# Residual and attention transposes in groups of eight, scale rows by transposes, 328 columns in the third projection

## The chip, the cores and the metric

The kernel runs on one core of one Trainium2 chip, in one launch. The metric is the device time in microseconds (us), the median of several runs. TensorE (PE) multiplies and transposes, VectorE (DVE) and ScalarE (ACT) work on tiles between SBUF and PSUM, GpSimd (POOL) does some elementwise work, and SyncE (SP) starts the weight transfers.

## The reference

Two stacks of transformer layers follow each other, on one sequence of 256 tokens with 1024 features, all in fp32. The first stack has one layer: a gated feed-forward of width 2816, a double mixer (banded attention with relative bias, and attention over the keys that an indexer picks), and a second gated feed-forward. The second has four layers of mixer and squared-ReLU feed-forward of width 4096; the mixers are stick-breaking attention, a short convolution, gated linear attention, and stick-breaking attention again.

```
h = rmsnorm(x, n2_g);  qa,ka,va,qb,kb,vb,qi,ki,wi,ga,gb = split(h @ w_in)
qb, kb, qi, ki = partial_rope(...)            # ki: one head of 64
merged = sigmoid(ga) * (mixer_a(qa,ka,va) @ w_a) + sigmoid(gb) * (mixer_b(qb,kb,vb,qi,ki,wi) @ w_b)
x = x + merged @ w_out
for i in range(4):                             # the second stack
    h = h + rms_norm(mixer(rms_norm(h)));  h = h + rms_norm(square(relu(rms_norm(h) @ w_up)) @ w_down)
```

## The kernel before

**Tiles.** The 256 tokens are two tiles of 128 (`t` is 0 or 1). The residual `x` lies in SBUF with tokens on the partitions. Every projection needs it turned, with features on the partitions. A transpose of a 128x128 block on TensorE does that, into PSUM; ScalarE copies the result as a rounded high part (`xhi`), VectorE subtracts to get the low part (`xlo`).

**Three products for one.** Weights come in parts of 128x2048, `raw`. ScalarE makes the high part `whi`, VectorE the low part `wlo`. Each fp32 product is three matmuls in a faster format: high x high, high x low, low x high (`split_mm`). One k step is one 128-row slice of features, hence three matmuls; eight k steps fill one job (a token tile times 512 columns, one PSUM bank).

**Stages.** A `bound` stage updates the residual and turns it, in four half turns (`turn_half(s, t, half)`, four transposes each, then a semaphore that ScalarE's copy waits for). They are placed between matmuls of the stage before and of the stage after: the two halves of tile 0 among the last matmuls of a feed-forward or of an output projection (`x_at`, and the `(1, 1) and k in (...)` lines), the two halves of tile 1 in the second job of the next stage (`turns_tile1`, at k steps 4 and 6). Each engine runs its own program in the order written; TensorE's order between the projections of a mixer is written in tables (`ab_between`, `sb_between`, `conv_between`, `gla_between`), which say at which job `j`, tile `t` and k step a piece of the mixer stands. `ab_turn`, `sb_turn`, `conv_turn` and `gla_turn` turn 256 columns of queries or keys: four transposes.

**Third projection of the first mixer.** Its first three jobs are queries, indexer queries, and a narrow one: keys `kb` (128 columns), the indexer key `ki` (64) twice, values `vb` (128), indexer weights `wi` (8), in all 392 columns. ScalarE's `evac` copies each job from PSUM to `proj`, scaled by the row's norm. GpSimd then applies the rotation (`rope_done`), for which the first four turns of that mixer wait.

**Scale rows.** In the squared feed-forward, hidden units lie on the partitions, so the norm of each token is needed as a row: `rows_of_scales` multiplies a broadcast column of `stat` with the identity. `gla_low` does the same for 96 partitions.

Of the kernel before, what the change touches and what calls it, by code (L numbers as in the profile page):

```python
# [41 lines left out]
C_SMALL, SMALL = C_KB, C_WI + 8 - C_KB  # L42
# [227 lines left out]
def build(nc, x_in, w_parts, gains, first_in, const_in, suffix_in, bias_line, conv_w, gla_low, gla_up, gla_b, out):  # L270
    STAGES, TOTAL = stage_list()

    with ExitStack() as ctx:
# [401 lines left out]
        def _(act):  # L675
# [127 lines left out]
            def lin(s):  # L803
# [4 lines left out]
                def evac(j, t):  # L808
# [4 lines left out]
                    width = job_width(mix, j)  # L813
                    ins = nc.scalar.activation(proj[:, t, j * BANK:j * BANK + width], ps[:, bank, 0:width], ACT.Copy,
                                               scale=stat[:, RS, ROW_NORM + t:ROW_NORM + t + 1])
# [1281 lines left out]
        def _(pe):  # L2097
# [41 lines left out]
            def first_jobs(s, bank_of, parts_of):  # L2139
# [24 lines left out]
            def ffn(s, gated):  # L2164
# [139 lines left out]
                x_at = {}  # L2304
# [8 lines left out]
                def after_tile1(i, j, kk):  # L2313
                    if (i, j, kk) in x_at:
                        turn_half(nxt, 0, x_at[i, j, kk])
# [39 lines left out]
            def ab_between(s, j, t, k):  # L2355
# [4 lines left out]
                elif at == (4, 1, 1):  # L2360
                    ab_turn(s, 1)
                    ab_turn(s, 2)
                elif at == (4, 1, 2):
# [11 lines left out]
                elif at == (7, 0, 0):  # L2375
                    ab_turn(s, 6)
                elif at == (7, 0, 1):
# [110 lines left out]
            def ab_tail(s, mix, out):  # L2488
# [38 lines left out]
                def rows(t, c, ks):  # L2527
                    for k in ks:
# [7 lines left out]
                        if (t, c) == (1, 1) and k in (2, 4):  # L2536
                            turn_half(nxt, 0, k // 2 - 1)
# [94 lines left out]
            def sb_between(s, j, t, k):  # L2632

                at = (j, t, k)
                if at == (2, 1, 3):
                    sb_turn(s, 0)
                elif at == (2, 1, 7):
# [5 lines left out]
                elif at == (4, 0, 1):  # L2643
                    sb_turn(s, 3)
                elif at == (4, 0, 3):
# [33 lines left out]
            def sb_out(s, mix):  # L2679
# [3 lines left out]
                def rows(t, c, ks):  # L2683
                    for k in ks:
# [5 lines left out]
                        if (t, c) == (1, 1) and k in (4, 6):  # L2690
                            turn_half(nxt, 0, k // 2 - 2)
# [54 lines left out]
            def conv_between(s, j, t, k):  # L2746

                at = (j, t, k)
                if at == (3, 0, 5):
                    conv_turn(s, 0)  # L2750
                elif at == (3, 0, 7):
                    conv_turn(s, 1)
                elif at == (4, 0, 5):
# [301 lines left out]
```

## Time and profile before

| | before |
|---|---|
| median of 3 runs | 1742.85 us (1742.76 to 1743.29) |
| the profiled execution | 1742.8 us |
| its span, first to last instruction | 1740.7 us |
| TensorE busy | 1725.8 us, 99% |
| VectorE, ScalarE, GpSimd busy | 1184.8, 1041.0, 145.8 us |
| mean granted TensorE clock | 0.999 |
| HBM read | 308.05 MB, 178 GB/s |

A row of a timeline gives the start in the span, the time that it lasts, engine, line, operation, output and inputs, and how many instructions it merges. Matmuls overlap: each lasts longer than the distance to the next start. The view of windows gives, for a stretch, TensorE's busy time, in brackets the number of instructions that touch the stretch, then the granted clock, the DMA share and GB/s.

### The profile page before, as it was taken

The page shows a single profiled execution, that of the slowest core. Times are in us where ns is not written, and L with a number is a line of the kernel's source. Part 1 is how long each engine was busy: PE and PEld are TensorE (multiplying, and loading weights), DVE is VectorE, ACT ScalarE, POOL GpSimd, SP SyncE. Part 2 cuts the span into 40 slices and gives each one's busy share as a digit, 9 for nine tenths or more (in the row PEclk, how much of TensorE's full clock was granted, in tenths as well). Part 3 has the DMA queues.
Part 4 walks back from the last instruction along what each step waited for, and adds up shares of the span by engine and source line. Part 5 has one row for each costly group of instructions (what it writes and reads, how often), then busy time and mean ns, then how long its engine had stood idle before and what let it go on. Part 6 is the DMA issues. An engine that isn't in the chain of part 4 may idle for free. (4 is left out here: it accounts for less than half of the span.)

```text
span 1740.7 us, 22543 instructions
## 1 busy us (share of the span) xinstructions
PE 1725.8 (99%) x8569; PEld 1425.7 (82%) x8569; DVE 1184.8 (68%) x1677; ACT 1041.0 (60%) x1653; POOL 145.8 (8%) x121
## 2 busy tenths in 40 slices
PE   8999999999999999999999999999999999999998
PEld 7888887788888877888888888887888888778887
DVE  6756567677666777766577766588776657777664
ACT  7755567757565766644475644477664447666542
POOL 0000011200000010211000111002021100102110
PEclk9999999999999999999999999999999999999999
DMA  8555454255554533555444555453455555326552
GB/s 322 200 183 196 154 210 146 97 194 197 190 194 157 218 121 122 205 187 184 186 185 170 213 186 190 170 205 146 157 203 185 184 186 187 129 114 216 186 191 73
DMA packets 44987, 310.55 MB, mean 178 GB/s; under 512 B 5232, under 2 KB 5616, under 8 KB 8400
## 3 DMA queue, kind: packets, MB, share of 16 engines
q1 hardware_dynamic: 44464, 307.96, 48.4%
q8 instruction: 68, 1.11, 0.3%
q0 software_dynamic: 272, 1.05, 0.2%
q14 instruction: 39, 0.32, 0.1%
q10 hardware_dynamic: 144, 0.11, 0.0%
HBM read 308.05 MB, written 1.05 MB: 178 GB/s over the span
## 5 line engine op out<-in xcount | busy, mean ns | idle before, releaser
L1282 DVE SCALAR_TENSOR_TENSOR wlo<-raw,first,whi 128x512 fp32r<-128x512 f32 x704 | 501.9, 775 | 120.3 <-ACT whi L695 119.8
L695 ACT ACTIVATE whi<-raw,first 128x512 fp32r<-128x512 f32 x704 | 449.6, 714 | 100.7 <-PE ps L2113 85.8
L2111 PE MATMUL ps<-whi,xs 128*128 128x512 f32 (+1 forms) x1184 | 475.9, 402 | 1.7 <-DVE wlo L1282 1.6
L2113 PE MATMUL ps<-whi,xs 128*128 128x512 f32 (+1 forms) x1184 | 461.8, 390 | 0.0
L2112 PE MATMUL ps<-wlo,xs 128*128 128x512 f32 (+1 forms) x1184 | 460.7, 389 | 0.0
L1279 DVE TENSOR_TENSOR wlo<-raw,whi 128x2048 fp32r<-128x2048 f32 x110 | 251.5, 2307 | 68.1 <-ACT whi L690 68.1
L2111 PE MATMUL ps<-whi,hhi 128*128 128x512 f32 x720 | 282.9, 393 | 0.4 <-DVE hlo L1410 0.4
L2113 PE MATMUL ps<-whi,hlo 128*128 128x512 f32 x720 | 280.8, 390 | 0.0
L2112 PE MATMUL ps<-wlo,hhi 128*128 128x512 f32 x720 | 280.5, 390 | 0.0
L2200 PE MATMUL ps<-xs,whi 128*128 128x512 f32 x768 | 273.4, 400 | 0.0
L2111 PEld LDWEIGHTS ps<-whi,xs 128*128 128x128 f32 x1184 | 222.4, 188 | 49.3 <-issue 4.1
L2113 PEld LDWEIGHTS ps<-whi,xs 128*128 128x128 f32 x1184 | 222.2, 188 | 47.2
L2112 PEld LDWEIGHTS ps<-wlo,xs 128*128 128x128 f32 x1184 | 222.8, 188 | 40.4
L690 ACT ACTIVATE whi<-raw 128x2048 fp32r<-128x2048 f32 x110 | 209.6, 1912 | 72.8 <-PE ps L2113 63.8
L2202 PE MATMUL ps<-xs,wlo 128*128 128x256 f32 x768 | 215.7, 281 | 0.0
L2200 PEld LDWEIGHTS ps<-xs,whi 128*128 128x128 f32 x768 | 144.3, 188 | 35.1
L2111 PEld LDWEIGHTS ps<-whi,hhi 128*128 128x128 f32 x720 | 135.2, 188 | 29.2 <-DVE hlo L1410 0.8
L2113 PEld LDWEIGHTS ps<-whi,hlo 128*128 128x128 f32 x720 | 135.1, 188 | 29.2
L2112 PEld LDWEIGHTS ps<-wlo,hhi 128*128 128x128 f32 x720 | 135.3, 188 | 27.1
L2202 PEld LDWEIGHTS ps<-xs,wlo 128*128 128x128 f32 x768 | 145.1, 189 | 0.8
L753 ACT ACTIVATE arena<-ps 128x512 f32<-128x512 f32 x48 | 28.7, 598 | 150.0 <-PE ps L2202 150.0
L1428 DVE TENSOR_TENSOR arena<-ps,arena 128x512 f32<-128x512 f32 x48 | 33.1, 691 | 113.8 <-ACT arena L753 113.8
(235 smaller groups left out, 1319.6 us busy)
## 6 DMA issues: line engine op xcount, KB each, us to landing
raw<-in_w_parts SPq DMA_DIRECT2D x285, 1024.0 KB, 4.8
gain<-in_gains SPq DMA_DIRECT2D x10, 512.0 KB, 6.3
x<-in_x SPq DMA_DIRECT2D x2, 512.0 KB, 6.6
raw<-in_w_parts SPq DMA_DIRECT2D x2, 512.0 KB, 6.1
arena<-in_bias_line POOLq DMA_DIRECT2D x1, 1024.0 KB, 11.6
out<-x SPq DMA_DIRECT2D x4, 256.0 KB, 2.0
const<-in_const_in SPq DMA_DIRECT2D x1, 288.0 KB, 13.4
wup<-in_gla_up SPq DMA_DIRECT2D x1, 192.0 KB, 12.4
```

Of the source, the lines that this page charges most:

```text
L690: nc.scalar.activation(whi[n % HIS][:], raw[n % LOS][:], ACT.Copy).then_inc(hi_ready, 1)
L695: nc.scalar.activation(whi[n % HIS][:, cols], raw[n % LOS][:, cols], ACT.Copy, scale=gcol[:, COLUMNS[n] + kk:COLUMNS[n] + kk + 1]).then_in ...
L753: nc.scalar.activation(LOWER[u], turned_banks(u, 1), ACT.Copy).then_inc(tcopy_ready, 1)
L1279: nc.vector.tensor_tensor(lo[:], whole[:], hi[:].bitcast(F32), ALU.subtract).then_inc(lo_ready, 1)
L1282: nc.vector.scalar_tensor_tensor(out=lo[:, cols], in0=whole[:, cols], scalar=gcol[:, COLUMNS[n] + kk:COLUMNS[n] + kk + 1], in1=hi[:, cols] ...
L1428: nc.vector.tensor_tensor(LOWER[u], turned_banks(u, 0), LOWER[u], ALU.add).then_inc(tsum_ready, 1)
L2111: nc.tensor.matmul(out_ap, a_hi, wh, start=first, stop=False)
L2112: nc.tensor.matmul(out_ap, a_hi, wl, start=False, stop=False)
L2113: return nc.tensor.matmul(out_ap, a_lo, wh, start=False, stop=last)
L2200: nc.tensor.matmul(ps[:, 4 + m, :], whi[n % HIS][:, cols], xs[:, k, :, :].rearrange("p h n -> p (h n)"), start=(k == 0), stop=False)
L2202: ins = nc.tensor.matmul(ps[:, 4 + m, 0:SEQ], wlo[n % LOS][:, cols], xhi[:, k, :], start=False, stop=(k == KT - 1))
```

## The change

1. **Residual.** Both halves of a tile are turned at one place, eight transposes in a row. Tile 1 at k step 4 (4 and 6 before); tile 0 at the first of its two places in the feed-forwards, and at the k step between its two places in the output projections.
2. **Mixers.** Turns that stood one to three k steps apart are joined in pairs; one group in the first mixer grows to twelve.
3. **Scale rows.** The matmul of the broadcast column with the identity becomes a transpose of the broadcast column.
4. **Third projection.** The indexer key stands once in the weights: 328 columns. ScalarE's copy writes it twice, in three pieces.

```diff
-C_SMALL, SMALL = C_KB, C_WI + 8 - C_KB
+C_SMALL, SMALL = C_KB, 128 + 64 + 128 + 8
...
-                    width = job_width(mix, j)
-                    ins = nc.scalar.activation(proj[:, t, j * BANK:j * BANK + width], ps[:, bank, 0:width], ACT.Copy,
-                                               scale=stat[:, RS, ROW_NORM + t:ROW_NORM + t + 1])
+                    if job_width(mix, j) == SMALL:
+                        pieces = ((C_KB, 0, 192), (C_KI + 64, 128, 64), (C_VB, 192, 136))
+                    else:
+                        pieces = ((j * BANK, 0, BANK),)
+                    for column, at, width in pieces:
+                        ins = nc.scalar.activation(proj[:, t, column:column + width], ps[:, bank, at:at + width], ACT.Copy,
+                                                   scale=stat[:, RS, ROW_NORM + t:ROW_NORM + t + 1])
...
                 def turns_tile1(k):
-                    if k in (4, 6):
-                        turn_half(turn, 1, k // 2 - 2)
+                    if k == 4:
+                        for half in range(2):
+                            turn_half(turn, 1, half)
...
-                        ins = nc.tensor.matmul(ps[:, 3, t * P:(t + 1) * P],
-                                               stat[:, RS, ROW_NORM + t:ROW_NORM + t + 1].to_broadcast([P, P]), ident,
-                                               start=True, stop=True)
+                        ins = nc.tensor.transpose(ps[:, 3, t * P:(t + 1) * P],
+                                                  stat[:, RS, ROW_NORM + t:ROW_NORM + t + 1].to_broadcast([P, P]), ident)
...
-                    low, high = (4, 5) if nxt["final"] else (2, 3) if gated else (4, 6)
-                    x_at = {places[low]: 0, places[high]: 1}
+                    low = 4 if nxt["final"] else 2 if gated else 4
+                    x_at = places[low]
...
-                elif at == (4, 1, 1):
+                elif at == (4, 1, 2):
                     ab_turn(s, 1)
                     ab_turn(s, 2)
-                elif at == (4, 1, 2):
                     ab_turn(s, 3)
...
-                        if (t, c) == (1, 1) and k in (2, 4):
-                            turn_half(nxt, 0, k // 2 - 1)
+                        if (t, c) == (1, 1) and k == 3:
+                            for half in range(2):
+                                turn_half(nxt, 0, half)
...
-                if at == (2, 1, 3):
+                if at == (2, 1, 5):
                     sb_turn(s, 0)
-                elif at == (2, 1, 7):
                     sb_turn(s, 1)
...
-                elif at == (2, 1, 2):
+                elif at == (2, 1, 3):
                     gla_turn(s, 0)
-                elif at == (2, 1, 4):
                     gla_turn(s, 1)
-                elif at == (2, 1, 6):
+                elif at == (2, 1, 7):
                     gla_turn(s, 2)
-                elif at == (3, 0, 1):
                     gla_turn(s, 3)
...
-    w_mix = np.concatenate([qb, qi, kb, ki, ki, vb, wi, np.zeros((D, C_QA - C_WI - 8), w.dtype),
+    w_mix = np.concatenate([qb, qi, kb, ki, vb, wi, np.zeros((D, BANK - SMALL), w.dtype),
```

The first mixer's other pair ((7, 0, 0) and (7, 0, 1), now both at (7, 0, 1)), the second pair of the stick-breaking mixer ((4, 0, 1) and (4, 0, 3), now (4, 0, 2)), the convolution's two ((3, 0, 5) and (3, 0, 7), now (3, 0, 6); the same in job 4), its output projection (2 and 4, now 3), the stick-breaking one's (4 and 6, now 5) and `gla_low` are changed in the same way.

TensorE's order at the end of the first gated feed-forward, before. `ps<-first,x` is a transpose of the residual, the others are the products with the last down weights:

```order
L2113 MATMUL ps<-whi,hlo 128x512
L2349 MATMUL ps<-first,x 128x128 x4
L2111 MATMUL ps<-whi,hhi 128x512
L2112 MATMUL ps<-wlo,hhi 128x512
L2113 MATMUL ps<-whi,hlo 128x512
L2111 MATMUL ps<-whi,hhi 128x512
L2112 MATMUL ps<-wlo,hhi 128x512
L2113 MATMUL ps<-whi,hlo 128x512
L2349 MATMUL ps<-first,x 128x128 x4
```

The same place now:

```order
L2117 MATMUL ps<-whi,hlo 128x512
L2354 MATMUL ps<-first,x 128x128 x8
L2115 MATMUL ps<-whi,hhi 128x512
L2116 MATMUL ps<-wlo,hhi 128x512
L2117 MATMUL ps<-whi,hlo 128x512
```

The second half has moved ahead of six matmuls and stands right behind the first. There are 21 such pairs of the residual, and in the whole order 42 groups `first,x` of four became 21 of eight.

ScalarE's order around the copies of the third projection, before. `proj<-ps,stat` is such a copy, `whi<-raw` the high part of a weight panel:

```order
L814 ACTIVATE proj<-ps,stat 128x512
L695 ACTIVATE whi<-raw_54,first 128x512
L814 ACTIVATE proj<-ps,stat 128x392
L695 ACTIVATE whi<-raw_54,first 128x512 x3
L695 ACTIVATE whi<-raw_49,first 128x512 x3
L814 ACTIVATE proj<-ps,stat 128x392
L695 ACTIVATE whi<-raw_49,first 128x512
L884 ACTIVATE arena<-ps 128x512
```

And now:

```order
L818 ACTIVATE proj<-ps,stat 128x512
L695 ACTIVATE whi<-raw_54,first 128x512
L818 ACTIVATE proj<-ps,stat 128x192
L818 ACTIVATE proj<-ps,stat 128x64
L818 ACTIVATE proj<-ps,stat 128x136
L695 ACTIVATE whi<-raw_54,first 128x512 x3
L695 ACTIVATE whi<-raw_49,first 128x512 x3
L818 ACTIVATE proj<-ps,stat 128x192
L818 ACTIVATE proj<-ps,stat 128x64
L818 ACTIVATE proj<-ps,stat 128x136
L695 ACTIVATE whi<-raw_49,first 128x512
L888 ACTIVATE arena<-ps 128x512
```

Each copy has become three, at the same places among the weight panels.

## Rows read from the trace of the kernel before

**Rows 1.** The page: engine, busy us, share of the span, instructions.
```profile
PE 1725.8 (99%) x8569; PEld 1425.7 (82%) x8569; DVE 1184.8 (68%) x1677; ACT 1041.0 (60%) x1653; POOL 145.8 (8%) x121
```
**Rows 2.** TensorE's waits: waiter, releaser, us in total, times, longest.
```profile
PE ps L2111 <- DVE wlo L1282: 1.6, 3, 0.6
...
PE ps L2842 <- ACT proj L814: 0.2, 1, 0.2
```
**Rows 3.** Windows, TensorE: stretch, its us, busy us (instructions), clock, DMA share, GB/s.
```profile
59.77:65.89 6.12, 6.12 (x29) 1.00 0.83 312
246.14:255.24 9.10, 9.10 (x49) 1.00 0.43 135
696.03:701.28 5.25, 5.25 (x28) 1.00 0.00 0
220.31:228.83 8.52, 8.52 (x50) 1.00 0.64 223
710.00:722.00 12.00, 12.00 (x76) 1.00 0.56 212
```
**Rows 4.** Timeline, TensorE's longest groups of transposes: start, us, engine, line, operation.
```profile
4.81 1.97 PE L2349 MATMUL ps<-first,x 128*128 128x128 f32 x8 [4.81 <-DMA first<-in_first_in]
...
246.37 1.03 PE L2430 MATMUL ps<-first,proj 128*128 128x128 f32 x8
...
716.90 1.47 PE L2225 MATMUL ps<-first,arena 128*128 128x128 f32 x12
```
**Rows 5.** Timeline: VectorE writes the residual, TensorE turns it.
```profile
1247.91 1.42 DVE L1337 SCALAR_TENSOR_TENSOR x<-arena,stat,x 128x512 f32<-128x512 f32 x2
...
1249.46 0.60 PE L2349 MATMUL ps<-first,x 128*128 128x128 f32 x4
```
**Rows 6.** Timeline, TensorE: a 256-wide matmul and the start behind it.
```profile
711.48 0.28 PE L2202 MATMUL ps<-xs,wlo 128*128 128x256 f32 x1
711.60 0.39 PE L2200 MATMUL ps<-xs,whi 128*128 128x512 f32 x1
```
**Rows 7.** Timeline, 224 to 238: ScalarE's copies, GpSimd's rotation, the first mixer turn.
```profile
224.93 0.57 ACT L814 ACTIVATE proj<-ps,stat 128x392 f32<-128x392 f32 x1
225.40 3.83 ACT L695 ACTIVATE whi<-raw,first 128x512 fp32r<-128x512 f32 x6
...
233.22 1.20 POOL L2037 TENSOR_TENSOR proj<-arena 128x320 f32<-128x320 f32 x1
...
237.04 0.60 PE L2430 MATMUL ps<-first,proj 128*128 128x128 f32 x4
```
**Rows 8.** Timeline, TensorE: two transposes at 182.29, scale rows at 710.80.
```profile
182.29 0.38 PE L2225 MATMUL ps<-first,arena 128*128 128x128 f32 x2
182.43 0.48 PE L2111 MATMUL ps<-whi,hhi 128*128 128x512 f32 x1
...
710.80 0.61 PE L2181 MATMUL ps<-first,stat 128*128 128x128 f32 x4
711.16 0.48 PE L2200 MATMUL ps<-xs,whi 128*128 128x512 f32 x1
```
**Rows 9.** Timeline, gated mixer: ScalarE, and TensorE's scale rows and gates.
```profile
1163.55 5.01 ACT L695 ACTIVATE whi<-raw,first 128x512 fp32r<-128x512 f32 x8
1167.38 0.60 PE L2803 MATMUL ps<-first,stat 128*96 128x128 f32 x4
1169.03 0.37 ACT L1202 ACTIVATE arena<-ps 96x256 f32<-96x256 f32 x1
1171.62 0.59 PE L2813 MATMUL ps<-hlo 96*128 96x256 f32 x3 [0.19 <-DVE hlo L1923]
```
**Rows 10.** Timeline, first mixer: VectorE's scores and last weight panel, TensorE's use.
```profile
319.36 0.96 DVE L1575 SCALAR_TENSOR_TENSOR proj<-ps,proj 128x768 f32<-128x768 f32 x1 [0.33 <-PE ps L2440]
...
321.28 0.74 DVE L1282 SCALAR_TENSOR_TENSOR wlo<-raw,first,whi 128x512 fp32r<-128x512 f32 x1
...
322.40 0.50 PE L2111 MATMUL ps<-whi,xs 128*128 128x512 f32 x1
```

More of the change, by code:

```diff
@@ L2374, in ab_between @@
                     ab_index(2)
-                elif at == (7, 0, 0):
+                elif at == (7, 0, 1):
                     ab_turn(s, 6)
-                elif at == (7, 0, 1):
                     ab_turn(s, 7)
@@ L2535, in rows @@
                             turned(out, t, 1)
-                        if (t, c) == (1, 1) and k in (2, 4):
-                            turn_half(nxt, 0, k // 2 - 1)
+                        if (t, c) == (1, 1) and k == 3:
+                            for half in range(2):
+                                turn_half(nxt, 0, half)
                         ins = split_mm(ps[:, 2 * t + c, :], xhi[:, k, t * P:(t + 1) * P], xlo[:, k, t * P:(t + 1) * P],
@@ L2642, in sb_between @@
                     sb_scores(s, 0)
-                elif at == (4, 0, 1):
+                elif at == (4, 0, 2):
                     sb_turn(s, 3)
-                elif at == (4, 0, 3):
                     sb_turn(s, 4)
@@ L2689, in rows @@
                             pe.wait_ge(xlo_ready, 4 * mix["n_xt"] + k // 2 + 1)
-                        if (t, c) == (1, 1) and k in (4, 6):
-                            turn_half(nxt, 0, k // 2 - 2)
+                        if (t, c) == (1, 1) and k == 5:
+                            for half in range(2):
+                                turn_half(nxt, 0, half)
                         ins = split_mm(ps[:, 2 * t + c, :], xhi[:, k, t * P:(t + 1) * P], xlo[:, k, t * P:(t + 1) * P],
@@ L2748, in conv_between @@
                 at = (j, t, k)
-                if at == (3, 0, 5):
+                if at == (3, 0, 6):
                     conv_turn(s, 0)
-                elif at == (3, 0, 7):
                     conv_turn(s, 1)
-                elif at == (4, 0, 5):
+                elif at == (4, 0, 6):
                     conv_turn(s, 2)
-                elif at == (4, 0, 7):
                     conv_turn(s, 3)
@@ L2772, in rows @@
                             pe.wait_ge(xlo_ready, 4 * mix["n_xt"] + k // 2 + 1)
-                        if (t, c) == (1, 1) and k in (2, 4):
-                            turn_half(nxt, 0, k // 2 - 1)
+                        if (t, c) == (1, 1) and k == 3:
+                            for half in range(2):
+                                turn_half(nxt, 0, half)
                         ins = split_mm(ps[:, 2 * t + c, :], xhi[:, k, t * P:(t + 1) * P], xlo[:, k, t * P:(t + 1) * P],
@@ L2802, in gla_low @@
                 for t in range(NT):
-                    ins = nc.tensor.matmul(ps[0:96, 1, t * P:(t + 1) * P],
-                                           stat[:, RS, ROW_NORM + t:ROW_NORM + t + 1].to_broadcast([P, 96]), ident,
-                                           start=True, stop=True)
+                    ins = nc.tensor.transpose(ps[0:96, 1, t * P:(t + 1) * P],
+                                              stat[:, RS, ROW_NORM + t:ROW_NORM + t + 1].to_broadcast([P, 96]), ident)
                 ins.then_inc(low_ready, 1)
@@ L2937, in rows @@
                             turned(s, 0, 1)
-                        if (t, c) == (1, 1) and k in (2, 4):
-                            turn_half(nxt, 0, k // 2 - 1)
+                        if (t, c) == (1, 1) and k == 3:
+                            for half in range(2):
+                                turn_half(nxt, 0, half)
                         ins = split_mm(ps[:, 2 * t + c, :], xhi[:, k, t * P:(t + 1) * P], xlo[:, k, t * P:(t + 1) * P],
```

5 lines of the change are left out of this document (2 added, 3 removed).

## The prediction

> **What bounds the kernel now.** I read the page's totals first, then TensorE's waits, then stretches of TensorE row by row. TensorE is busy for 1725.8 of 1740.7 us, VectorE and ScalarE 68% and 60% [rows 1], and TensorE's waits are short: 4.81 us for the first load [rows 4], 1.6 for weights at the start, down to 0.2 for the last in the list [rows 2]. So the time is TensorE's stream, and an edit is worth what it takes from or puts into that stream, as far as no wait gives it back. Busy time is no measure here: a row lasts 0.39 us and the next starts after 0.23, so I count from start to start. In a calm stretch 27 matmuls of 512 columns (the row counts one more at each end) take 6.12 us, 0.2267 each [rows 3].
>
> **Joined turns.** A turn group is four transposes. Eight in a row last 1.03 us, of which the last one's 0.27 is a full duration; seven steps take 0.76, so 0.1086 us per transpose [rows 4]. What does it cost to enter and leave a group? Stretch 696.03 to 701.28 holds 19 matmuls and two groups of four: 5.25 - 19 x 0.2267 - 8 x 0.1086 = 0.074, or 0.037 per group. Stretch 246.14 to 255.24 holds 32 matmuls and three groups, of eight, four and four: 9.10 - 32 x 0.2267 - 16 x 0.1086 = 0.108, or 0.036 per group [rows 3, 4]. (Each count in the rows has one instruction more, begun before the stretch.) So a group of eight pays the same entry as one of four, and a join saves 0.036 us. It comes in small pieces: the dozen matmuls behind a group start 0.23 to 0.24 apart before they settle.
>
> The residual had 42 groups of four (and one of eight already joined) and now has 21 of eight: 21 joins. The mixers join 10 times: 2 in the first mixer, 4 in the two stick-breaking ones, 2 in the convolution, 2 in the gated one. The last two I count at nothing (below). 29 x 0.036 = 1.04 us. Bounds: at the low end nothing, since the first two steps behind a group alone show no entry at all; at the high end 31 x 0.047 = 1.46, with 0.02 us of rounding added to the 0.074 of the two groups.
>
> **What moves with them.** In each pair one half turns earlier and one later, by one to three k steps of 0.68 us (3 x 0.2267). The earlier half needs its x. The tightest place is the residual behind the gated mixer: VectorE writes both halves of x until 1249.33, the turns start at 1249.46 [rows 5]; the second half now starts 0.43 later, so no wait. I take it as the worst of the 21 places, since the profile names no wait of a turn for x. The later half has its ScalarE copy and VectorE remainder, 0.6 and 0.7 us, and at least three k steps to the next stage's first matmul; I cost this at nothing. If that cover were gone it would be up to 0.5 us in each of 21 places.
>
> **Third projection, 328 for 392 columns.** 48 matmuls. From the first start, 220.31, to the first 512-wide start behind the last, 228.83, they take 8.52 us: 0.1775 each [rows 3]. A 256-wide matmul takes 0.12 to the next start [rows 6]. Between 256 and 392 columns the slope gives 0.150 at 328; between 392 and 512 (0.1775 and 0.2267) it gives 0.151. Saved: 48 x 0.027 = 1.28 us, bounds 1.25 and 1.40. The pace of weight loads is no floor here, for transposes with as many weight columns step by 0.109.
>
> The price is on ScalarE: one copy of 392 columns becomes three, of 192, 64 and 136. A 392-wide copy lasts 0.57 and the next instruction starts after 0.47 [rows 7]. Three such would be 0.94 more; with 328 columns among them I take 0.3. Behind the copy stands GpSimd's rotation: two tiles until 234.42, needed by the turns at 237.04 [rows 7]: 2.62 us of slack. TensorE arrives 0.64 sooner (24 matmuls), the copy ends 0.3 later: 1.7 us are left (1.0 with 0.94), no wait.
>
> **Scale rows.** Four stages turn two scale columns by ordinary fp32 matmuls, and the trace shows four passes, not two: 0.36 from 710.80 to the next matmul. Two transposes at 182.29 need 0.14 to the next [rows 8]. So a transpose is one pass and each stage saves 0.22: 0.88 us in four. Bounds: nothing, if the transposes need two passes too, and 0.90. The gated mixer does the same once more with 96 columns, but that place waits: TensorE comes to the gate matmuls, which wait for a chain that starts on ScalarE at 1169.03, 1.65 us after the first scale row, because ScalarE works through eight weight copies first [rows 9]. The 0.22 becomes a longer wait there: worth zero, at most 0.22. That mixer's own two joins lie between this wait and the next, for a ScalarE copy [rows 2], and go the same way.
>
> **Sum.** 1.04 + 1.28 + 0.88 = 3.20 us. The profiled execution took 1742.8 us (span 1740.7), the median of the runs is 1742.85; 1742.85 - 3.20 gives 1739.65 us, 0.18% less.
>
> **A rule against it.** The join makes transposes stand longer in a row, up to twelve in the first mixer. Twelve of them at 716.90 take 1.47 us, and the granted clock is 1.00, the 2.4 GHz level, from 710 to 722 [rows 3, 4]. The Trainium skill, page "TensorE: Matmul & The Clock Gate", section "Part 4: PE-mode transpose", says that a transpose does not count as activity for the clock as a matmul does; by that rule longer groups and the scale rows as transposes could only bring the clock nearer to falling. The trace disagrees with it as a worry, as the row of twelve shows; what the fall would cost is the fourth rival.
>
> **Rivals.**
> 1. The entry is not per group: the matmuls behind a group of eight recover twice as slowly, and joins give 0 to 0.4 us. For: only one group of eight stands in the stretch, with others close by. Against: both stretches give 0.036. Time: 2.16 + 0.2, so 1740.5 us.
> 2. Time is given back in waits that other engines set, as in the gated mixer. The place is the first mixer's attention, where VectorE is loaded: the last weight panel is ready at 322.02 and TensorE takes it at 322.40 [rows 10], 0.38 us of slack, while TensorE would come 1.3 us sooner. Against: VectorE waited for TensorE's scores shortly before, at 319.36 (0.33 us) [rows 10], so its chain moves along. If it doesn't, 0.9 us return there and as much again elsewhere: 1741.3 us.
> 3. The scale rows don't do what they say (two passes for a transpose of a broadcast column): 0.88 is lost, 1740.5 us.
> 4. Slower: the clock falls in the groups of eight. The first eight transposes of the program took 1.97 us where eight took 1.03 later [rows 4]; what slowed them isn't shown, but 0.94 more is the nearest price for slow transposes. Were it so in each of the 21 new residual groups, 20 us would be added and 3.2 saved: 1760 us. It decides from four such groups on (4 x 0.94 is over 3.2). Against it is the row of twelve.
>
> **Chances.** Forecast 0.70, its own range 1739.1 to 1740.2. Rivals 1 and 3 together 0.16, rival 2 0.10, rival 4 0.04. All high ends together are 1.40 + 0.90 + 1.46 + 0.22 = 3.98, or 1738.9. At the other end rivals 1 and 3 give 1740.5, rival 2 1741.3; with both unknowns at nothing the 1.25 of the projection alone leaves 1741.6. The range is 1738.9 to 1741.2. What a measurement of this kernel can tell from no change is about 0.2%, 3.5 us, so the line is 1739.36, just under my number. Of the forecast's 0.70 I put 0.28 below it: faster 0.28, within 0.68, slower 0.04.
>
> **What would show it.** Scale rows with half the count of rows and 0.22 us less to the next matmul; in the third projection starts 0.15 apart; around a group of eight 0.90 us more than its matmuls need, against 0.94 now for two of four; the wait for the gate matmuls longer by about 0.2; no new releaser in the list of TensorE's waits. Starts over 0.24 apart that go on behind a group of eight speak for rival 1, a new wait for a turned half, for weights or for rotated keys for rival 2, a granted clock under 1.00 for rival 4. The forecast is wrong if the saving is under 2.2 or over 4 us.

## The result, and the profile after

| | before | after |
|---|---|---|
| median of the runs on the same chip | 1742.95 us | 1738.18 us (1737.76 to 1738.50) |
| ratio of the medians, 95% interval | | 0.9972 (0.9964 to 0.9980) |
| profiled execution, span | 1742.8, 1740.7 us | 1738.5, 1736.4 us |

The change saves 4.77 us by the medians (0.27%) and 4.3 us between the two profiled executions. The forecast was 3.20 us less, 1739.65 us, with a range from 1738.9. The result is below that range, and the saving is over the 4 us at which the prediction itself called its forecast wrong. One of the ten runs of the kernel before took 6117 us; the other nine lie between 1742.47 and 1743.29, and their median is 1742.93.

The page of the changed kernel (engine, busy us, share of the span, instructions), and the list of TensorE's waits (waiter, releaser, us in total, times, longest):

```profile
PE 1722.2 (99%) x8559; PEld 1425.2 (82%) x8559; DVE 1183.6 (68%) x1677; ACT 1040.5 (60%) x1657; POOL 144.5 (8%) x121
```

```profile
PE ps L2354 <- DMA first<-in_first_in: 4.8, 1, 4.8
PE ps L2618 <- DVE hlo L1739: 1.0, 2, 0.5
PE ps L2354 <- DVE arena L1919: 0.7, 1, 0.7
PE ps L2115 <- DVE wlo L1286: 0.6, 2, 0.3
PE ps L2814 <- DVE hlo L1927: 0.4, 1, 0.4
PE ps L2843 <- ACT proj L818: 0.3, 1, 0.3
```

Against [rows 1] TensorE has ten instructions fewer (five places with scale rows, two instead of four passes each), and ScalarE four more than it had (two tiles with three copies instead of one). Against [rows 2] the waits for `proj` (0.2 then, 0.3 now) and for the gates' `hlo` (0.2 then [rows 9], 0.4 now) have grown a little. The second is what the forecast asked for, but a second profile of the changed kernel has 0.2 there again (below). The waits for `wlo` (L1282 before, L1286 now) come to 0.6 instead of 1.6; they lie in the first 17 us, and a second profile of the changed kernel has 1.4 for them. No new releaser appears. TensorE's stream still sets the time, so the question stays how long the stream is from start to start.

Windows of TensorE in the changed kernel. The columns are the stretch, its us, busy us (instructions), granted clock, DMA share, GB/s. Each stretch goes from one start to another, and the count has one or two instructions more, begun before it:

```profile
220.13:227.28 7.15, 7.15 (x50) 1.00 0.72 256
709.19:713.36 4.17, 4.17 (x27) 1.00 0.99 404
733.03:741.51 8.48, 8.48 (x50) 1.00 0.54 191
1439.45:1447.14 7.69, 7.69 (x40) 1.00 0.01 2
```

The same in the kernel before, where its rows were not shown yet:

```profile
711.60:715.83 4.23, 4.23 (x26) 1.00 1.00 418
735.57:744.05 8.48, 8.48 (x50) 1.00 0.60 191
1443.21:1450.95 7.74, 7.74 (x40) 1.00 0.01 2
```

Read them in pairs:
- 220.13: the 48 matmuls of the third projection, 7.15 us, where [rows 3] has 8.52. That is 0.149 each instead of 0.1775, and 1.36 to 1.37 us saved.
- 1439.45 and 1443.21: 30 matmuls of 512 columns and eight residual transposes, in one group after, in two before. 7.69 against 7.74: the join saves 0.05 here.
- 709.19 and 711.60: twelve pairs of matmuls in a squared feed-forward, right behind the scale rows. Nothing of the change touches them, and yet they need 4.17 us instead of 4.23.
- 733.03 and 735.57: 24 pairs of the same two lines in a later loop, 8.48 in both.

The third line is the surprise. A pair there is a 512-wide matmul (L2200 before, L2204 after) and a 256-wide one (L2202, L2206). The timeline of the kernel before (start, us, engine, line, operation), going on from 711.60 in [rows 6]:

```profile
711.83 0.28 PE L2202 MATMUL ps<-xs,wlo 128*128 128x256 f32 x1
711.94 0.40 PE L2200 MATMUL ps<-xs,whi 128*128 128x512 f32 x1
712.18 0.28 PE L2202 MATMUL ps<-xs,wlo 128*128 128x256 f32 x1
712.30 0.40 PE L2200 MATMUL ps<-xs,whi 128*128 128x512 f32 x1
712.54 0.28 PE L2202 MATMUL ps<-xs,wlo 128*128 128x256 f32 x1
712.65 0.40 PE L2200 MATMUL ps<-xs,whi 128*128 128x512 f32 x1
```

and of the changed kernel:

```profile
708.63 0.38 PE L2186 MATMUL ps<-first,stat 128*128 128x128 f32 x2
708.76 0.48 PE L2204 MATMUL ps<-xs,whi 128*128 128x512 f32 x1
...
709.54 0.39 PE L2204 MATMUL ps<-xs,whi 128*128 128x512 f32 x1
709.77 0.28 PE L2206 MATMUL ps<-xs,wlo 128*128 128x256 f32 x1
709.89 0.39 PE L2204 MATMUL ps<-xs,whi 128*128 128x512 f32 x1
710.12 0.28 PE L2206 MATMUL ps<-xs,wlo 128*128 128x256 f32 x1
710.24 0.39 PE L2204 MATMUL ps<-xs,whi 128*128 128x512 f32 x1
```

Before, three pairs go from 711.60 to 712.65, 1.05 to 1.06 us, in a rhythm that repeats every three pairs. After, two pairs go from 709.54 to 710.24, 0.35 each. Over the twelve pairs of the windows that is 353 ns a pair before (4.23 / 12) and 347 after (4.17 / 12). At 733.03 the pairs take 353 in the changed kernel too (8.48 / 24). So the same two instructions in turn have a slow and a fast rhythm, both at clock 1.00.

The scale rows themselves: 708.63 to 708.76, 0.13 us, where [rows 8] has 0.36. Both numbers of the forecast, 0.14 to the next matmul and 0.22 saved, are met, and the saving went on behind them.

### The profile page after: what moved, and what is told of

Read it like the earlier page. It is cut to its first block and busy times, and to the rows that moved or that the text cites. A ratio compares the mean times of both kernels' runs of the same rounds, so it can differ in the third digit from the quotient of the medians.

```text
span 1736.4 us, 22528 instructions
## 1 busy us (share of the span) xinstructions
PE 1722.2 (99%) x8559; PEld 1425.2 (82%) x8559; DVE 1183.6 (68%) x1677; ACT 1040.5 (60%) x1657; POOL 144.5 (8%) x121
## 3 DMA queue, kind: packets, MB, share of 16 engines
q0 software_dynamic: 272, 1.05, 0.2%
HBM read 308.05 MB, written 1.05 MB: 178 GB/s over the span
## 5 line engine op out<-in xcount | busy, mean ns | idle before, releaser
L1286 DVE SCALAR_TENSOR_TENSOR wlo<-raw,first,whi 128x512 fp32r<-128x512 f32 x704 | 501.7, 774 | 121.2 <-ACT whi L695 120.6
L2204 PE MATMUL ps<-xs,whi 128*128 128x512 f32 x768 | 273.0, 399 | 0.0
L2206 PE MATMUL ps<-xs,wlo 128*128 128x256 f32 x768 | 215.6, 281 | 0.0
L2204 PEld LDWEIGHTS ps<-xs,whi 128*128 128x128 f32 x768 | 144.3, 188 | 34.8
L2206 PEld LDWEIGHTS ps<-xs,wlo 128*128 128x128 f32 x768 | 145.1, 189 | 0.8
```

Source lines behind the costliest of these rows:

```text
L1286: nc.vector.scalar_tensor_tensor(out=lo[:, cols], in0=whole[:, cols], scalar=gcol[:, COLUMNS[n] + kk:COLUMNS[n] + kk + 1], in1=hi[:, cols] ...
L2204: nc.tensor.matmul(ps[:, 4 + m, :], whi[n % HIS][:, cols], xs[:, k, :, :].rearrange("p h n -> p (h n)"), start=(k == 0), stop=False)
L2206: ins = nc.tensor.matmul(ps[:, 4 + m, 0:SEQ], wlo[n % LOS][:, cols], xhi[:, k, :], start=False, stop=(k == KT - 1))
```

## The experiments

"Against before" is the difference of the median from the median of the kernel before on the same chip in the same session (1742.86 to 1743.01); the changed kernel stands at -4.77. The ten runs of one kernel (eight of e6_scale_one, four of e7_two_two, five of e12_four_four) lie within 0.2 to 1.1 us of each other; only those of e9_wide spread wider, by 1.9. Within a session the medians are then good to some 0.2 us, an estimate from that spread. The 95% intervals in the table are wider, about 0.0009 or 1.6 us to either side for most: by them the four parts alone can hardly be told from no change, nor two theories that are half a microsecond apart. Such theories are told apart here by stretches of the trace, and a median is only held against them. The runs e9_wide to e12_four_four were measured on another chip than the rest of the experiments, each against the kernel before on its own chip.

| run | what | us | against before | ratio, 95% interval |
|---|---|---|---|---|
| e1_scale | scale rows alone | 1741.50 | -1.41 | 0.9992 (0.9983 to 1.0001) |
| e2_proj | third projection alone | 1741.18 | -1.73 | 0.9990 (0.9981 to 1.0000) |
| e3_res | residual joins alone | 1741.56 | -1.35 | 0.9992 (0.9982 to 1.0001) |
| e4_mixers | mixer joins alone | 1742.44 | -0.47 | 0.9998 (0.9989 to 1.0007) |
| e5_scale_twice | after, scale transposes twice | 1739.49 | -3.37 | 0.9981 (0.9972 to 0.9990) |
| e6_scale_one | after, one ordinary matmul | 1738.26 | -4.60 | 0.9973 (0.9962 to 0.9984) |
| e7_two_two | after, pairs as 512, 512, 256, 256 | 1734.11 | -8.75 | 0.9950 (0.9935 to 0.9964) |
| e8_quarters | after, residual groups of two | 1741.40 | -1.46 | 0.9991 (0.9982 to 1.0001) |
| e9_wide | after, 392 columns again | 1740.06 | -2.95 | 0.9983 (0.9974 to 0.9992) |
| e12_four_four | after, four 512 and four 256 | 1736.65 | -6.36 | 0.9964 (0.9949 to 0.9978) |

The four parts alone add up to 1.41 + 1.73 + 1.35 + 0.47 = 4.96 us, the whole is 4.77: as far as medians of this precision tell, they hardly touch each other.

### The parts, one at a time

**Scale rows alone.**

```diff
-  ins = nc.tensor.matmul(ps[:, 3, ...], stat[...].to_broadcast([P, P]), ident, start=True, stop=True)
+  ins = nc.tensor.transpose(ps[:, 3, ...], stat[...].to_broadcast([P, P]), ident)
```

The gated mixer's scale rows are changed in the same way. (`...` in the cuts of code here stands for what is left out.)

> The kernel before with one part of the change: the scale rows by two transposes a stage instead of two ordinary matmuls (gated mixer's scale rows too), everything else as before. Theory A (a matmul of this kind has two passes, a transpose one, and nothing behind it changes; the forecast's 0.22 us a stage): 4 x 0.22 = 0.9 us faster, 1741.9 us. Theory B (two effects: 0.227 us at the place itself, and about 0.14 us a stage because the 16 pairs of matmuls behind it in the squared loop run at 346.7 ns a pair instead of 353): 4 x 0.367 = 1.47 us faster, 1741.35 us, and those pairs show 346.7 ns a pair although nothing else is changed. Rival C (the faster pairs come from the joined residual group of eight turns, not from the scale rows): 0.9 us faster, pairs at 353 ns.

Measured: -1.41 us. Twelve pairs behind the scale rows in this kernel, and 24 of a later loop:

```profile
711.53:715.69 4.16, 4.16 (x26) 1.00 0.99 404
...
735.37:743.85 8.48, 8.48 (x51) 1.00 0.54 192
```

Compared matmul by matmul with the kernel before, this trace gains 0.37, 0.36, 0.36 and 0.36 us at the four scale-row places and what follows them, 1.45 in all. The trace bears out theory B: 0.22 at the place and 0.14 behind it, with the pairs in the fast rhythm though nothing else is changed. Rival C falls here already, and again with the next run but one.

**Third projection alone.** Edit: the constant for the width (328), the three pieces of the copy and the order of the packed weight columns, as in the change.

> The kernel before with 328 instead of 392 columns in the third projection and its three-piece copy, everything else as before. Forecast's theory: 48 x 0.0267 = 1.28 us faster, 1741.5 us, with the matmuls at 177.5 - 26.7 = 150.8 ns. Rival (the trace of the changed kernel: 28.4 ns a matmul and some more at the edges): 1.36 to 1.41 us faster, 1741.4 us, matmuls at 149.1 ns. If ScalarE's extra pieces cost anything on the way to the end: less than 1.2 us.

Measured: -1.73 us, more than either theory has. The trace gives 1.41 at the projection, of which the 48 matmuls are 8.51 - 7.15 = 1.36. The next 0.34 come 330 us later, at one wait, looked at below. The three pieces cost nothing that shows.

**Residual joins alone.** Edit: both halves turned at one k step, in all the places of the residual.

> The kernel before with the residual turns in groups of eight, everything else as before (20 joins). Forecast's theory (each group of short transposes among matmuls has an entry price of 0.036 us): 20 x 0.036 = 0.72 us faster, 1742.1 us. Rival (the joins also carry the faster pairs behind the scale rows): 0.72 + 4 x 0.14 = 1.3 us faster, 1741.5 us. Rival (no entry price): no change, 1742.85 us.

Measured: -1.35 us. The twelve pairs behind the scale rows are slow:

```profile
711.70:715.94 4.24, 4.24 (x26) 1.00 1.02 426
```

so the rival's reason does not hold, though its number (1.3) is met. The steps of the trace at the joins are 0.01 to 0.07 us each, 0.77 in all, as the forecast's theory says (21 joins in the trace, where the expectation counted 20). The rest of the 1.35 is not placed. The profiled execution, 1742.01, is the slowest of the ten and gains only 0.8 us in its trace: besides the joins, 0.45 at the gates, where the wait was 0.35 us shorter, against 0.26 lost at the start of the program and 0.15 at the wait in the second gated feed-forward. These three move between executions (see the waits below).

**Mixer joins alone.** Edit: each pair of turn calls of the four mixers at one place.

> The kernel before with the turns of the four mixers joined in pairs, everything else as before (9 joins, 2 of them in the gated mixer, where a wait behind them takes them back). Forecast's theory: 7 x 0.036 = 0.25 us faster, 1742.6 us. Rival (waits set by VectorE take it all back): no change, 1742.85 us. If one of the joined groups comes too late for its reader, or delays a matmul group that VectorE waits for: slower by 0.2 to 0.5 us.

Measured: -0.47 us. The trace has ten joins, two of them in the gated mixer (the expectation counted nine), with steps of 0.01 to 0.07 us at the joins outside the gated mixer, 0.32 in all. In the gated mixer it is 0.17 ahead behind the joins, and 0.18 of it goes again at the next wait, for the copy of `proj`. That is the give-back that the forecast described for these joins, in its place and of its size.

### What makes the pairs fast

**Scale transposes issued twice** (four short passes ahead of the loop, as before, but of the other kind).

```diff
+  for _ in range(2):
       ins = nc.tensor.transpose(ps[:, 3, ...], stat[...].to_broadcast([P, P]), ident)
```

> The changed kernel with each of the two scale-row transposes of a squared feed-forward issued twice (four transposes instead of two, the second writing the same row again). Question: are the faster pairs behind the scale rows (346.7 ns instead of 353) a matter of the kind of instruction, or of how many there are? Theory K (kind: short transposes ahead of the loop give the faster pairs): the place itself costs 2 x 0.109 = 0.22 us a stage more, the pairs stay at 346.7 ns, 4 x 0.22 = 0.87 us slower than the changed kernel, 1739.05 us. Theory N (number, or rather the moment at which the loop is entered: four of these passes ahead give the slow pairs, as in the kernel before): 0.22 + 0.14 us a stage, 4 x 0.36 = 1.45 us slower, 1739.6 us, and the pairs at 353 ns.

Measured: -3.37, so 1.40 us slower than the changed kernel, where theory N has 1.45.

```profile
709.43:713.67 4.24, 4.24 (x27) 1.00 0.99 410
```

Slow pairs behind four transposes: it is not the kind. Against the changed kernel's trace the four stages lose 0.36, 0.36, 0.32 and 0.36 us, as theory N says. (The two traces differ by only 0.85 in all, because the gate wait was 0.52 shorter in this one.)

**One ordinary matmul** (two passes), its row used for both tiles.

```diff
-  for t in range(NT):
-      ins = nc.tensor.transpose(ps[:, 3, ...], ...)
+  for t in range(1):
+      ins = nc.tensor.matmul(ps[:, 3, 0:P], ..., ident, start=True, stop=True)
```

> The changed kernel with one ordinary matmul for the first tile's scale row in place of the two transposes, the row copied for both tiles (the second tile's own scale row is left out). One ordinary matmul with fp32 operands shows as two passes in the trace, as many as two transposes. Theory N (number): same as the changed kernel, 1738.2 us, pairs at 346.7 ns. Theory K (kind): the pairs go back to 353 ns, 4 x 0.14 = 0.55 us slower, 1738.7 us.

Measured: -4.60, equal to the changed kernel within what the runs tell.

```profile
709.33:713.49 4.16, 4.16 (x26) 1.00 1.01 420
```

Fast pairs behind an ordinary matmul. In these runs two passes ahead of the first loop give the fast rhythm and four the slow one, of either kind, as theory N says. Whether the number itself is the cause is told by the next run, made for something else.

**Residual groups of two.** Eleven groups of eight become four groups of two each.

```diff
-  if k == 4:
-      for half in range(2):
-          turn_half(turn, 1, half)
+  if k in (4, 5, 6, 7):
+      turn_half(turn, 1, (k - 4) // 2, k % 2)
```

The new fourth argument of `turn_half` picks two of the four blocks of a half.

> The changed kernel with the 11 groups of eight residual transposes in each stage's second job broken into four groups of two (33 groups more, the same number of transposes). Forecast's theory (each group among matmuls has an entry price of 0.036 us, whatever its size): 33 x 0.036 = 1.2 us slower, 1739.4 us. Rival (the price lies in how the matmuls behind a group run, 232 to 235 ns instead of 227 until they settle, and a group of two leaves them settled, as the two scale-row transposes do): less than half of that, 1738.2 to 1738.8 us.

Measured: -1.46, so 3.3 us slower than the changed kernel. Neither number is met, and the trace (2.6 us later than the changed kernel's) shows that only a quarter of that is entries. One of the eleven places, the one of the 1439.45 window above:

```profile
1441.68:1449.45 7.77, 7.77 (x39) 1.00 0.01 2
```

7.77 for 7.69 with three groups more, 0.027 a group. Ten of the eleven places lose 0.05 or 0.08 us each and come to 0.67 us, 0.02 a group; the first lies among the waits at the start of the program and can't be read off. An entry price there is, but with groups of two it is nearer 0.02 than 0.036. The other losses against the changed kernel's trace: 0.68 us at the gate wait, 0.49 at a new wait at 408.6 and 0.25 at 38.7 (both at TensorE's turns of the hidden values, L2228; the first for VectorE's L1426), and 0.03, 0.21, 0.25 and 0.22 in the four stages from the scale rows to the end of the loops behind them. There the first matmul of the loop comes 0.15 us behind the second transpose (709.72) where the changed kernel needs 0.03. Its twelve pairs are fast at the first stage and slow at the second:

```profile
710.14:714.30 4.16, 4.16 (x27) 1.00 1.00 421
...
983.37:987.61 4.24, 4.24 (x27) 1.00 1.01 421
```

Ahead of both stand the same two transposes. Only the delay differs, 0.152 and 0.146 us (0.149 and 0.156 at the third and fourth, both slow). So the number of passes is not the cause in itself. The same is seen in one kernel run twice: a loop of eight pairs in the third squared feed-forward, behind twelve transposes of hidden values, is slow in the first profile of the changed kernel and fast in the second (e10_after_again, below). Six of its pairs in the first, and the same six in the second:

```profile
1281.28:1283.40 2.12, 2.12 (x14) 1.00 0.01 4
```

```profile
1281.23:1283.31 2.08, 2.08 (x15) 1.00 0.01 4
```

That is 353 and 347 ns a pair from one kernel. The twelve transposes ahead step alike, 109 ns each and 28 from the last to the first matmul, but for the first of them, with 108 ns in one and 113 in the other. That the moment of entry decides, and the number of passes only sets that moment, fits all of this, but it is argued and not shown: no run moves the moment alone, and what makes a moment a good one stays open.

### Another order of the pairs

**Two and two.**

```diff
   for m in (2 * u, 2 * u + 1):
       cols = ...
       nc.tensor.matmul(ps[:, 4 + m, :], whi..., xs..., start=(k == 0), stop=False)
+  for m in (2 * u, 2 * u + 1):
+      cols = ...
       ins = nc.tensor.matmul(ps[:, 4 + m, 0:SEQ], wlo..., xhi[:, k, :], ...)
```

> The changed kernel with the loop of the squared feed-forwards issuing, for each slab, its two 512-wide matmuls first and then its two 256-wide ones, in place of 512, 256, 512, 256. All of its 768 pairs but 64 run at 353 ns now. Theory A (the slow pairs are a rhythm between the alternation of widths and the loading of weights, which another order breaks): pairs at 346.7 ns, 704 x 6.3 ns = 4.4 us faster, 1733.8 us. Theory B (mixed widths always run slow unless entered as behind the two transposes): no change, 1738.2 us. Rival C (a weight load of 128 columns does not fit behind a 256-wide matmul as well as behind a 512-wide one, and two short ones in a row expose it): slower, by 352 x some 10 ns = 3.5 us.

Measured: 1734.11 us, -8.75, so 4.0 us faster than the changed kernel and the fastest kernel of all here, 0.5% under the kernel before. Theory A's time is nearly met (1733.8), theory B and rival C fall. Its twelve pairs behind the scale rows and 24 of a later loop:

```profile
709.36:713.55 4.19, 4.19 (x25) 1.00 1.01 420
733.16:741.52 8.36, 8.36 (x49) 1.00 0.53 194
```

8.36 / 24 = 348 ns a pair, where the old order has 353 and theory A expected 346.7. From one 32-pair loop to the next it is 22.03 us (732.71 to 754.74) against 22.24 in the changed kernel (732.69 to 754.93). Taken to the nanosecond the difference is 0.206; twenty such loops give 20 x 0.206 = 4.1 us, the whole of the gain. Of the 0.206, 32 x 0.0048 = 0.15 lies in the pairs and the rest in the matmuls behind them. Behind the scale rows, where the pairs were fast already, the new order is a little slower (4.19 for 4.17).

**Four and four.** The same with the loops over two slabs at a time. The weights of both are waited for at once; the trace shows no wait of TensorE there.

> The changed kernel with the squared feed-forwards' loop issuing four 512-wide matmuls and then four 256-wide ones (two slabs at a time). With two and two (the run before) a pair takes 348.0 ns where the shortest seen is 346.7. Theory A (each change of width costs a little, so fewer changes cost less): 346.7 to 347.5 ns a pair, 0.4 to 0.9 us faster than two and two, 1733.2 to 1733.7 us. Theory B (the rhythm alone decides, and other orders can hit a bad one): anywhere between 348 and 353 ns, 1734.1 to 1738 us. If waiting for two slabs' weights at once holds TensorE up, slower than that.

Measured: 1736.65, -6.36, 2.4 us slower than two and two, each against the kernel before.

```profile
733.92:742.33 8.41, 8.41 (x50) 1.00 0.60 200
```

8.41 / 24 = 350 ns a pair. Theory A, that each change of width costs, is wrong: half the changes cost more. Pair and time lie where theory B has them. The order has to be tried.

### The width alone, and the two waits

**392 columns in the changed kernel.**

```diff
-  return SMALL if mix["kind"] == "mix_ab" and BANK * j == C_SMALL else BANK
+  return 392 if mix["kind"] == "mix_ab" and BANK * j == C_SMALL else BANK
```

The test that chooses the three pieces asks for 392 as well, so they stay.

> The changed kernel with 392 columns issued in the third projection instead of 328 (the 64 more are padding that nobody reads), while the three-piece copy and the packing of the weights stay. Theory A (all of the gain of that part is TensorE's columns): matmuls at 177.5 ns again, 1.41 us slower than the changed kernel, and the wait ahead of the second gated feed-forward's last down block (at 555 to 557 us) back at 0.5 to 0.8 us instead of 0.34, another 0.3 us: 1739.9 us. Theory B (the wait there depends on the weight transfers alone, not on when TensorE comes): 1739.6 us with that wait at 0.34 us. Rival (the three pieces cost ScalarE something that the changed kernel's time holds): more than 1740.0 us.

Measured: 1740.06 (1738.97 to 1740.91, the widest spread of all), -2.95, so 1.8 us slower than the changed kernel.

```profile
220.46:228.97 8.51, 8.51 (x50) 1.00 0.61 226
```

The 48 matmuls take their old 8.51 us, and against the changed kernel's trace that is 1.42 us in one step and nothing else at the projection. The time is nearer to theory A and the rival, but the wait at 556.5 is 0.36 us, as theory B has it (one profile tells little there, as the table below shows). The remaining 0.4 us of the median is not placed: the profiled execution was 1739.8, and its trace also has 0.33 us more at the start of the program and 0.47 less at the gates than the changed kernel's.

**Both kernels once more.**

> The changed kernel once more, unchanged, for a second profile: whether its wait ahead of the gated mixer's gate matmuls (0.81 us in the first profile, between 0.23 and 1.49 us in the kernels run since) belongs to the kernel or to the execution. If to the kernel: 0.8 us again. If to the execution (a weight transfer's landing): another value, and the span moves by as much.

> The kernel before once more, unchanged, for a second profile. The waits ahead of the gate matmuls (0.58 us) and ahead of the second gated feed-forward's last down block (0.66 us) come out the same if they belong to the kernel, elsewhere if they belong to the execution.

Measured: 1738.46 and 1743.07 us, 4.61 apart. The start-to-start times of TensorE at the three waits (all in ns; without a wait the first would be some 28, from the second of two transposes to the matmul behind it, and the second 227, the step of a 512-wide matmul):

| kernel | second gated feed-forward, 555 to 557 us | gates, 1167 to 1171 us | keys' turn behind them |
|---|---|---|---|
| before | 663 | 577 | 552 |
| before again | 720 | 587 | 557 |
| e1_scale | 675 | 815 | 553 |
| e3_res | 809 | 230 | 571 |
| e4_mixers | 493 | 588 | 768 |
| e2_proj | 315 | 577 | 553 |
| after | 363 | 810 | 743 |
| after again | 393 | 594 | 762 |
| e5_scale_twice | 285 | 286 | 716 |
| e6_scale_one | 181 | 384 | 740 |
| e7_two_two | 519 | 432 | 741 |
| e8_quarters | 356 | 1490 | 752 |
| e9_wide | 362 | 336 | 742 |
| e12_four_four | 609 | 234 | 716 |

The third column belongs to the kernel: 0.55 to 0.57 without the mixer joins, 0.72 to 0.77 with them. The second moves with the execution: 810 and 594 for one and the same kernel. So does the first. The kernels e5, e6, e7 and e12 differ from the changed kernel only from the first squared feed-forward on, at some 700 us, and have 285, 181, 519 and 609 there, where the changed kernel has 363 and 393. With the three-piece copy and its packing of the weights it is 181 to 609 in nine profiles, without them 493 to 809 in five: shorter as a rule, but the two ranges overlap. The timeline of the kernel before at that place:

```profile
553.24 2.56 ACT L695 ACTIVATE whi<-raw,first 128x512 fp32r<-128x512 f32 x4 [0.97 <-DMA raw<-in_w_parts]
...
555.71 0.36 ACT L721 ACTIVATE hhi<-ps 128x256 fp32r<-128x256 f32 x1
...
557.13 0.50 PE L2111 MATMUL ps<-whi,hhi 128*128 128x512 f32 x1 [0.39 <-DVE hlo L1410]
```

and of the changed kernel:

```profile
551.26 2.57 ACT L695 ACTIVATE whi<-raw,first 128x512 fp32r<-128x512 f32 x4 [0.68 <-DMA raw<-in_w_parts]
...
553.73 0.36 ACT L721 ACTIVATE hhi<-ps 128x256 fp32r<-128x256 f32 x1
```

ScalarE waits for a weight transfer (0.97 before, 0.68 after), copies four pieces of it, and only then takes the small copy L721 for which, by way of VectorE's `hlo`, TensorE waits. Before, ScalarE is idle for 0.29 us more, and TensorE starts 0.3 us later behind its turn. The other kernels go the same way: ScalarE waited 0.63 us for that transfer in e2_proj, 0.83 in e7_two_two and 0.93 in e12_four_four, with 315, 519 and 609 ns in the table. Whether the new packing brings the transfer sooner, or these executions happened to, was not tried and stays open.

At the gates it is the same queue. In the changed kernel's two profiles:

```profile
1166.73 0.72 ACT L695 ACTIVATE whi<-raw,first 128x512 fp32r<-128x512 f32 x1 [0.85 <-DMA raw<-in_w_parts]
...
1168.36 0.71 PE L2814 MATMUL ps<-hlo 96*128 96x256 f32 x4 [0.42 <-DVE hlo L1927]
```

```profile
1166.66 0.72 ACT L695 ACTIVATE whi<-raw,first 128x512 fp32r<-128x512 f32 x1 [0.55 <-DMA raw<-in_w_parts]
...
1168.29 0.71 PE L2814 MATMUL ps<-hlo 96*128 96x256 f32 x4 [0.21 <-DVE hlo L1927]
```

The weight copy in front of the small ones waited for its transfer 0.85 us once and 0.55 once, and TensorE 0.42 and 0.21. Over all kernels it went from 230 to 1490 ns.

## Why the prediction was wrong, step by step

Predicted 3.20 us, measured 4.77. Between the two profiled executions the difference is 4.3, and TensorE's starts, compared one by one, place it:

| term | predicted | in the trace |
|---|---|---|
| residual joins | 21 x 0.036 = 0.76 | 0.77 |
| mixer joins outside the gated mixer | 8 x 0.036 = 0.29 | 0.23 |
| third projection | 1.28 (1.25 to 1.40) | 1.41 |
| scale rows, four stages | 0.88 (0 to 0.90) | 0.37, 0.37, 0.36, 0.37 = 1.46 |
| gated mixer: scale rows and gate wait | 0 | 0.01 |
| gated mixer: joins and next wait | 0 | +0.19, -0.18 |
| wait in the second gated feed-forward | none | 0.30 |
| start of the program, and the wait at 185 us | none | 0.22, -0.11 |

The second profiles of the two kernels, e11_before_again and e10_after_again, differ by 4.59 us. They have the same steps at the joins and the projection, 0.36 to 0.37 at the scale rows and 0.33 at the wait in the second gated feed-forward, but 0.22 more at the gates, where that wait did not grow (587 and 594 ns).

- **The step that failed is the scale-row term and its upper bound.** It was priced as two passes fewer, 0.22 us a stage, with 0.90 as the most. That price was right, 0.23 at the place; what was wrong was that nothing behind it changes. The 16 pairs of the next loop ran in the fast rhythm instead of the slow one and gave 0.14 us more per stage. Part one alone gave 1.41 us, and putting two more passes in took 1.40 away again. The trace of the kernel before held a sign of it: [rows 6] has one step of 0.12 behind a 256-wide matmul, and the steps of several pairs in a row would have shown that it is not the same each time. The forecast looked at rhythm in the matmuls behind a turn group ("0.23 to 0.24 apart before they settle") and not in the loop that the scale rows lead into.
- **A wait that got shorter.** The forecast asked only where saved time is given back (its second rival). It did not ask which wait might get shorter. The one in the second gated feed-forward did, by 0.30 and 0.33 us in the two pairs of profiles. It moves by more than that among kernels that are the same up to there (181 to 609 ns), so it is not shown that the change made it shorter.
- **Third projection: mechanism right, size off.** 48 x 0.027 = 1.28 was forecast; the window shows 0.149 us each instead of 0.150 to 0.151, which makes 1.36, and 0.05 more comes at the edges. With 1.41 it lies 0.01 above its upper bound. ScalarE's three pieces cost nothing, as said, and the rotation was not late.
- **Joined turns: right in the sum.** 0.77 and 0.23 for 0.76 and 0.29. A fixed price per group is not what the trace has, though: the single joins give 0.01 to 0.07 us, and groups of two cost 0.02 each, not 0.036. Rival 1, that long groups recover more slowly, falls.
- **Gated mixer: right for the joins, open for the scale rows.** The 0.19 us of the joins is gone again at the next wait. The 0.22 of the scale rows became a longer gate wait in the first profile (577 to 810 ns), as forecast. In the second it did not (587 and 594), and the saving was kept; in the changed kernel's variants the step is 234 to 432 ns, but for one with 1490. The forecast took a place that varies for a fixed one, and put at nothing what was worth 0 to 0.22 in these two pairs, the most that the prediction allowed for it.
- **Rivals 2 and 3** did not come: no attention wait grew, and a transpose of a broadcast column is one pass. **Rival 4** neither: the granted clock is 1.00 in every window shown, that with a group of eight among them.

The medians differ by 0.4 to 0.5 us more than the two profiled executions do: the profiled run of the changed kernel was its slowest of ten (1738.50), the one of the kernel before 0.15 under its median. So of the 1.57 us that were missed, some 0.6 are the rhythm behind the scale rows, 0.3 the shorter wait, 0.13 the projection, 0.1 the start of the program, and the remaining 0.4 to 0.5 is not placed; the gate wait, 0.22 shorter in the second profile, can be part of it. With a scale-row bound of 1.5 the lower end of the range would have been 1738.3 instead of 1738.9, at the edge of the result (1737.76 to 1738.50). It was a sum of high ends, each of which was only as high as the mechanism that had been thought of.

## What to carry to other kernels

When TensorE's stream is the bound and everything is at full clock, read the start-to-start times of several repeats of the loop behind an edit, not only those of the edit: a loop of mixed widths can have two rhythms, and what stands ahead of it can change which one it runs in. If the same instructions take 353 ns here and 347 there, try their order; issuing the wide ones first gave 4.0 us, nearly as much as the whole change. And bound a term from above by what the neighbours could gain as well, not only by the instructions removed.

## What the runs showed of the hardware that was not expected

- A 512-wide and a 256-wide matmul in turn take 346.7 or 353.3 ns a pair at a granted clock of 1.00, and keep the rhythm in which they begin until short transposes interrupt it: the fast one over 16 pairs here, the slow one over 32. Which of the two it is follows neither from the kind nor from the number of the passes ahead: with the same two transposes ahead and a delay of 152 ns it was the fast one, with 146, 149 and 156 the slow one, and one loop of the changed kernel was slow in one execution and fast in the next.
- The same matmuls in other orders: 348 ns a pair as two and two, 350 as four and four. The Trainium skill, page "TensorE: Matmul & The Clock Gate", section "Back-to-back issue gap", says that in a stream of weight loads and matmuls the spacing is set by both, and gives N/2.4 + 2.5 ns as the gap of an isolated matmul of N columns. By that formula a pair would be 768 / 2.4 + 5 = 325 ns as an estimate; the trace has 347 at best. A single matmul of 512 columns, 216 ns by the formula, takes 227 here. The first half of the rule may be what the orders show, but no run here takes the loads apart from the matmuls.
- The same 30 matmuls and eight transposes take 7.69 us with one group, 7.74 with two and 7.77 with four. Less 30 x 0.2267 and 8 x 0.1086 that leaves 0.02, 0.07 and 0.10 us. The price of an entry is no constant: 0.02, 0.035 and 0.025 a group.
- A profile of the same kernel taken twice had one wait at 0.42 and at 0.21 us, for a weight transfer that landed 0.3 us sooner for ScalarE. A difference of this size at one wait, in one profile, does not show an effect of a change.
